# Sums of squares for five RMS-norm tiles: VectorE adds neighbouring squares in pairs, TensorE sums four chunks in place of eight

## The edit

`PAIRED` names five tiles by norm and tile of 512 tokens. For those, once four squares are written, one VectorE addition of 2 x 512 columns in bf16 adds chunk k+1 to chunk k and chunk k+3 to chunk k+2, in place, and TensorE sums chunks k and k+2 alone. Existing helpers are used: `two` makes one access pattern of two blocks, `ew` issues an elementwise operation on VectorE.

```diff
+PAIRED = [(3, 1), (2, 3), (1, 2), (1, 1), (4, 1)]
...
                 p.op(alts, None, [xr], [r_], None)
-                MMS([(PS(bank, 0, n), onesN, o, c == 0, c == 7)], [CR1, r_], [PR(bank)])
+                if (gidx, c0 // 512) not in PAIRED:
+                    MMS([(PS(bank, 0, n), onesN, o, c == 0, c == 7)], [CR1, r_], [PR(bank)])
+                elif c % 4 == 3:
+                    k = c - 3
+                    a, b = two(*[(u, [v]) for u, v in (sq_at(gidx, k, c0, n), sq_at(gidx, k + 2, c0, n))]), \
+                        two(*[(u, [v]) for u, v in (sq_at(gidx, k + 1, c0, n), sq_at(gidx, k + 3, c0, n))])
+                    ew(a, a, b, ALU.add, 2 * n)
+                    for i in (k, k + 2):
+                        o, r_ = sq_at(gidx, i, c0, n)
+                        MMS([(PS(bank, 0, n), onesN, o, i == 0, i == 6)], [CR1, r_], [PR(bank)])
```

## The computation

```python
def rms_norm(x, g):
    xf = x.astype(jnp.float32)
    y = xf * lax.rsqrt(jnp.mean(xf * xf, axis=-1, keepdims=True) + EPS)
    return (y * g.astype(jnp.float32)).astype(x.dtype)

def sq_relu_mlp(h, w_up, w_down):
    a = jax.nn.relu(h @ w_up)
    return (a * a) @ w_down

for i in range(DEPTH):
    h = rms_norm(x, norm_mix[i])
    if i % N_MIXERS == 0:
        x = x + dilated_attention_mixer(h, *mixer_params[i])
    else:
        x = x + short_conv_mixer(h, *mixer_params[i])
    x = x + sq_relu_mlp(rms_norm(x, norm_mlp[i]), *mlp_params[i])
return rms_norm(x, final_norm)
```

## The kernel as it stood

| | |
|---|---|
| time, median of 3 runs | 1356.69 us (1355.96 to 1357.48) |
| the profiled execution: its time, its span | 1355.96 us, 1354.4 us |
| TensorE matmul busy | 1304.5 us (96%), 6603 matmuls |
| VectorE busy | 1003.6 us (74%), 1628 instructions |
| ScalarE busy | 767.5 us (57%), 1291 instructions |
| GpSimd busy | 96.6 us (7%) |
| granted TensorE clock, mean over the span | 0.994 to 0.996 of full speed on the 8 cores |

### Its profile

How to read it: one execution, slowest core, us unless ns; L and a number is a source line. 1 busy time by engine, 2 the same in 40 slices (tenths; PEclk the granted TensorE clock), 3 DMA queues, 4 the chain that set the end, 5 groups by cost and what they waited for, 6 DMA issues and landing times.

```text
span 1354.4 us, 20651 instructions; the slowest of 8 cores (1352.2 to 1354.4 us)
## 1 busy us (share of the span) xinstructions
PE 1304.5 (96%) x6603; PEld 625.6 (46%) x6727; DVE 1003.6 (74%) x1628; ACT 767.5 (57%) x1291; POOL 96.6 (7%) x154
## 2 busy tenths in 40 slices
PE   3999999899999999999999999999999999999997
PEld 2555654444444444444444444444444444444445
DVE  3776668889687677676578789888777677677578
ACT  2667677897661652742768445533751742733665
POOL 3100001200000000000000000000000000000032
PEclk9999999899999999999999999999999999999999
DMA  9852329660022222223325132360122222223206
GB/s 253 181 148 68 111 56 189 193 171 0 1 47 47 47 39 42 46 47 56 53 80 129 28 63 34 64 169 1 32 40 40 48 47 47 44 36 62 47 17 249
DMA packets 28681, 103.98 MB, mean 77 GB/s; under 512 B 3888, under 2 KB 6304, under 8 KB 25376
## 3 DMA queue, kind: packets, MB, share of 16 engines
q0 software_dynamic: 16928, 58.99, 24.3%
q1 hardware_dynamic: 10960, 43.11, 9.6%
q10 hardware_dynamic: 688, 0.56, 0.1%
HBM read 131.63 MB, written 12.70 MB: 107 GB/s over the span
## 4 chain that ended last, share of the span: by engine, by line
PE 93%; DMA 2%; DVE 2%; issue 1%; ACT 1%; POOL 0%; DVEq 0%; ACTq 0%; POOLq 0%
PE psum L403 93%; DMA arena<-wv 2%; DVE arena L421 1%; DVE arena L424 1%; ACT arena L416 1%; DVE psum L421 0%; ACT arena L431 0%; ACT arena L648 0%; POOL arena L437 0%; ACT psum L416 0%; ACT arena L553 0%; DVEq L296 0%; DVEq L365 0%; ACTq L296 0%; DVE arena L433 0%
## 5 line engine op out<-in xcount | busy, mean ns | idle before, releaser
L403 PE MATMUL psum<-arena 128*128 128x512 bf16 (+6 forms) x6603 | 1304.5, 363 | 41.9 <-DMA arena<-cst 13.9
L403 PEld LDWEIGHTS psum<-arena 128*128 128x128 bf16 (+1 forms) x6727 | 625.6, 101 | 720.6 <-issue 78.0
L421 DVE TENSOR_TENSOR arena<-arena,psum 128x512 f32<-128x512 f32 (+2 forms) x328 | 227.0, 704 | 79.0 <-PE psum L403 73.2
L416 ACT ACTIVATE arena<-psum 128x512 bf16<-128x512 f32 (+3 forms) x296 | 190.9, 659 | 83.0 <-PE psum L403 72.6
L1121 DVE TENSOR_TENSOR arena<-arena 128x512 bf16<-128x512 bf16 (+1 forms) x444 | 222.3, 528 | 14.3 <-DMA arena<-win 3.6
L421 DVE TENSOR_TENSOR arena<-arena 128x512 f32<-128x512 f32 (+4 forms) x215 | 182.0, 873 | 27.4 <-ACT arena L416 10.6
L416 ACT ACTIVATE psum<-psum 128x512 f32<-128x512 f32 x144 | 84.0, 584 | 201.3 <-PE psum L403 193.1
L421 DVE TENSOR_TENSOR psum<-arena,psum 128x512 f32<-128x512 f32 x144 | 100.1, 695 | 122.8 <-PE psum L403 121.7
L424 DVE SCALAR_TENSOR_TENSOR arena<-arena 128x512 bf16<-128x512 f32 (+4 forms) x210 | 158.5, 797 | 18.8 <-ACT arena L416 18.6
L431 ACT COPY arena<-psum 128x512 f32<-128x512 f32 (+1 forms) x177 | 105.1, 595 | 117.7 <-PE psum L403 114.2
L431 ACT CAST arena<-psum 128x512 bf16<-128x512 f32 (+2 forms) x132 | 81.5, 622 | 68.7 <-PE psum L403 67.3
(11 more groups left out here) (28 smaller groups left out, 114.1 us busy)
## 6 DMA issues: line engine op xcount, KB each, us to landing
arena<-wup POOLq DMA_DIRECT2D x32, 512.0 KB, 6.0
arena<-wdn POOLq DMA_DIRECT2D x32, 512.0 KB, 6.0
arena<-xT SPq DMA_DIRECT2D x8, 1024.0 KB, 24.8
arena<-arena SPq DMA_DIRECT2D x30, 256.0 KB, 3.4
arena<-scr SPq DMA_DIRECT2D x28, 256.0 KB, 4.9
arena<-xT POOLq DMA_DIRECT2D x6, 1024.0 KB, 12.5
arena<-win POOLq DMA_DIRECT2D x12, 512.0 KB, 6.0
outT<-arena SPq DMA_DIRECT2D x12, 512.0 KB, 3.6
```

What stands on the lines that cost most here:

```text
L403: i = e.matmul(o, lhsT=l, rhs=r, start=s0, stop=s1, skip_group_check=True)
L416: return p.op("act", lambda e: e.activation(out=out, in_=in_, func=func, **kw), R, W, c_act(n, ps) + (0.09 if scale is not None and not is ...
L421: return p.op(eng, lambda e: e.tensor_tensor(out=out, in0=in0, in1=in1, op=op), R, W, cost)
```

## A guess before measuring

TensorE was taken to bound the kernel where the change acts: 1356.7 less 4.4 us of matmuls gives 1352.3, and a few tenths lost to late VectorE work lead to 1352.6 us, range 1350.8 to 1355.6.

## Timing with the edit

The edit hardly moved the run time (-0.32%).

The changed kernel takes 1352.21 us (median of 6 runs, 1351.66 to 1353.18) against 1356.76 us (median of 6 runs, 1355.96 to 1357.48): a ratio of 0.9968, 95% interval 0.9957 to 0.9978. It is 4.55 us faster. In the profiled execution the slowest core's span went from 1354.4 to 1351.3 us.

The account below looks back on a forecast made before the run.

Parts of the forecast that it names:

- TensorE sets the pace where the change acts: In the four stretches holding the five tiles, TensorE is busy 52.79 of 53, 56.74 of 57, 48.74 of 49, 31.89 of 32 us.
- 20 matmuls at 0.219 us, 4.4 us, all on the path: On TensorE, each of five tiles sums four chunks in place of eight, which shortens the span by 4.4 us.
- Ten additions, 6.9 us of VectorE, hidden in its idle time: Two 686 ns additions per tile fit VectorE's idle time: 6 to 10 us in three stretches, 5 us in the last.
- The feared way to a slower kernel: Additions ahead of PSUM evictions make TensorE wait out all ten: about 1359.2 us; slower by over 0.2% had chance 0.07.
- the longer way to a tile's reciprocal root: Additions lengthen the way from a tile's last square to its reciprocal root, while other tiles' products fill TensorE; no size given.
- The squares: The five tiles' squares were to stay as they were, on ScalarE for the most part; no size given.
- A few tenths lost to a late eviction or seed: VectorE delivers an eviction or seed late, above all at the last tile before the tail, losing a few tenths of a us.
- The total: Whole kernel: 1352.6 us predicted, range 1350.8 to 1355.6; faster by over 0.2% had chance 0.66.

## Review

### Why the prediction was right

The main cause: 20 matmuls of 512 columns left TensorE, which sets the pace from about 290 us to the end, and each took its own 0.216 us of the time with it, 4.32 us of the 5.44 us by which TensorE's work past 290 us became shorter. With the 20 matmuls put back and everything else kept as changed, that stretch took 1054.31 us in place of 1049.99, and the kernel was level with the one before (ratio 0.9997, 0.9988 to 1.0006).

- **TensorE sets the pace where the change acts.** Right. It is busy 53.00 of 53, 57.00 of 57, 49.00 of 49 and 32.00 of 32 us in the four stretches of the changed kernel too, at full clock.
- **20 matmuls at 0.219 us, 4.4 us, all on the path.** Right; the price is 0.216 us, which gives 4.32. The 0.219 came from dividing a piece of the chain (10.74 us) by the 49 records in it, and such a piece ends with the last matmul's whole duration of 0.379 us. A stretch of 279 matmuls gives 0.216. The Trainium skill, "TensorE: Matmul & The Clock Gate", section "Wait — 56ns, not 53.3ns?", states 215.7 ns from start to start for a matmul of 512 columns at the full clock; the trace agrees, with 0.216 us.
- **Ten additions, 6.9 us of VectorE, hidden in its idle time.** Right in effect, a little low in size: 7.6 us of busy time, as one of the ten took 1.76 us and not 0.69. With the additions cut to two columns VectorE had 4.9 us less to do, and TensorE's stretch took 1050.20 us in place of 1049.99. The feared way to a slower kernel, additions in front of evictions with TensorE waiting, did not come about, and the longer way to a tile's reciprocal root brought no pause of TensorE that the kernel before didn't have. The squares did not quite stay where they were: two of them went from ScalarE to VectorE. An addition of 128x1024 bf16 costs VectorE no more than one of 128x512 float32, which the trace of before has at 686 ns as well; so two chunks are added to two others for the price of one float32 addition of a single chunk. The Trainium skill, "VectorE: DVE Perf Modes", section "The perf-mode tier table", states that a two-input elementwise operation on bf16 in SBUF runs at twice the rate of float32; the trace agrees, with 686 ns for 1024 columns of bf16 and for 512 of float32.
- **A few tenths lost to a late eviction or seed.** Wrong in sign; this is the step that failed. The prediction took the rest of the program to stay where it was. But the builder's scheduler places all operations anew, and with tile 1 of norm 3 paired, TensorE's own products in the second MLP came in another order: one of them moved from 12 matmuls behind to 36 ahead of the product that ScalarE copies within PSUM, so the bank that this copy writes was empty in time (the two kernels with the pauses have the first order, the four without them the second; no run moves that product alone). Two pauses of TensorE went away, worth 1.12 us. That it is the order, and neither the lighter TensorE nor the work of VectorE, is shown: with the order kept and the 20 matmuls back, the 1.12 us stayed; with the order kept and the additions cut to two columns, the pauses stayed away; with this tile alone paired, its 0.86 us of matmuls came with 1.13 us more; with the other four tiles paired, the pauses were in the trace as before, and the stretch was shorter by 16 matmuls and nothing else.
- **The total.** 1352.6 us were forecast and 1352.21 measured, but the closeness is partly luck: it owes something to two terms that the forecast didn't have and that nearly cancel. TensorE's stretch past 290 us became 5.44 us shorter, and the time only 4.55. The interval of the ratio, 3.0 to 5.8 us, holds both, so the 0.9 us between need not come from the change. They lie ahead of that stretch (where TensorE's order is the same in both kernels), in the 8 to 9 us from TensorE's last weight load to the end, and outside the spans. The median time less the stretch is 301.3 us before, 302.2 in the changed kernel and 301.3 to 301.9 in the four kernels of the experiments, two of which have the changed kernel's order throughout. In the profiled executions the stretch began on average over the cores at 289.8 us before and at 290.8 us after, and TensorE's granted clock differs there: from 30 to 33 us it was 1.00 on all cores before, and 0.50 to 0.79 on four of the eight after. No run here shows that the change lengthens this part.

### What to carry to other kernels

On an engine that was busy without a break, an instruction taken off was worth its own start-to-start distance, and work given to an engine with idle time cost nothing, as the tile was not waited for: VectorE added 2 x 512 bf16 columns in 0.69 us (once in 1.76) to save TensorE 2 x 0.216 us. Where a scheduler in the builder places all operations, any change can also reshuffle the engines' order, and a gain or loss of a microsecond far from the edit can come from that: keep the order and undo the edit alone, to tell the two apart. Before a wait is put down to the order of the engine that was waited for, see in what order the waiting engine itself issued its work. To see effects this small, count from an instruction that all variants issue in the same place to the end of the engine that sets the pace, and use counts that are complete (weight loads) where matmul records are missing.

### What the runs showed of the hardware

On the eight cores of the changed kernel's profiled execution, TensorE's work from its 1781st weight load to its end took the same time within 0.02 us, though the spans of these cores differ by 3.8 us. Spans of the changed kernel's cores and their granted clock:

```profile
core 2: 1347.5 us, clock 0.995
...
core 6: 1351.3 us, clock 0.992
```

The stretch of 1049.99 us begins at 289.22 us on core 2 and at 293.53 us on core 6, 4.31 us later, and 3.63 of that are there early: the 61st weight load is at 30.15 and 33.78 us. TensorE waits for a load from memory on both cores and goes on at 26.35 and 27.09 us, after 1.80 and 2.97 us of idling. Then its granted clock differs (stretch, length, busy us and count of PE, PEld, DVE, ACT and POOL, granted clock, DMA share, GB/s; two rows of core 2, then two of core 6):

```profile
27.00:30.00 3.00, 2.95 (x22) 2.03 (x21) 2.78 (x8) 2.31 (x6) 0.14 (x1) 1.00 0.96 325
30.00:33.00 3.00, 3.00 (x24) 2.14 (x23) 0.74 (x2) 2.01 (x5) 2.46 (x3) 1.00 0.99 347
27.00:30.00 3.00, 2.91 (x12) 1.62 (x13) 2.34 (x5) 0.52 (x2) 0.87 (x2) 0.50 0.98 339
30.00:33.00 3.00, 3.00 (x12) 1.60 (x11) 0.00 (x0) 2.34 (x6) 1.64 (x2) 0.50 1.02 355
```

At 1.00, which is 2.4 GHz, core 2 issued 22 and 24 matmuls in these 3 us each; at 0.50, which is 1.2 GHz, core 6 issued 12 and 12. Other cores fit: core 4, at 1.00, has its 61st weight load at 30.70 us, and cores 0 and 3, at 0.50 to 0.60, have it at 33.16 and 33.37 us. So most of what sets the cores of this execution apart happens in the first 34 us, where some have half the clock behind the wait for the load, and nothing of it behind 294 us until TensorE's work ends.

Two pauses of 0.99 and 0.50 us between weight loads, 1.49 us together, cost 1.12 us at the end, and the matmul rows show 0.65 and 0.15 us for them. The weight load behind each pause was followed by the next one after 0.03 us and not after 0.216, which gives back 0.18 us for each. A pause read off a single row, of either kind, was not its price.
